# Weight loads around the first two expert groups of a two-layer decoder trunk

## What was changed

Three things change. The scaling of the memory in layer 1 moves from ahead of the second group to behind its gathers. Units 0 and 1 of each layer's first two groups hold a quarter of the rows of four experts instead of half of the rows of two, and each is given back by itself. In layer 2, units 6 and 7 of the second group are loaded into the first two `spare` buffers, and no longer take a turn in the ring.

```diff
+AGAIN = [(DEPTH - 1, 1, _n) for _n in SPARE_UNITS[0:2]]
+
 RING = []
 for _l in range(DEPTH):
     RING += [("dense", _l, _u) for _u in DENSE[_l]]
     RING += [("moe", _l, 0, _n) for _n in range(MOE_UNITS) if _n not in SPARE_UNITS]
-    RING += [("moe", _l, _q, _n) for _q in range(1, NQ) for _n in range(MOE_UNITS)]
+    RING += [("moe", _l, _q, _n) for _q in range(1, NQ) for _n in range(MOE_UNITS) if (_l, _q, _n) not in AGAIN]
...
             def ring_load(l, q, n):
+                if (l, q, n) in AGAIN:
+                    i = SPARE_UNITS.index(n)
+                    sp.wait_ge(*used(first, l * NQ, n + 1))
+                    alone(sp)
+                    sp.dma_start(by_expert(spare[i]), expert_rows(l, q, n)).then_inc(spare_in[i], 16)
+                    return
                 i = RING_AT["moe", l, q, n]
                 slot_free(i)
+                if q < 2 and n < 2:
+
+                    w = a["exp_w1"][l][four(QUAD, q * QUAD)].rearrange("e (p c) n -> p e (c n)", p=P)
+                    sp.dma_start(ring[:, i % SLOTS, :].rearrange("p (e n) -> p e n", e=QUAD),
+                                 w[:, :, n * 1024:(n + 1) * 1024]).then_inc(landed[i % SLOTS], 16)
+                    return
...
-                if gates_known:
-                    gates_known()
+                if meanwhile:
+                    meanwhile()
                 v.tensor_tensor(SELG, SEL, my_gates, ALU.mult).then_inc(s.selg_ready, 1)
...
+                def next_memory():
+
+                    dve.wait_ge(gain_in, at(gain_in, 1, 16))
+                    gain_memT(1)
+                    dve.wait_ge(params_in, at(params_in, 1, 16 * N_PARAMS))
+
...
                 for q in range(NQ):
-                    if l == 0 and q == 1:
-
-                        dve.wait_ge(gain_in, at(gain_in, 1, 16))
-                        gain_memT(1)
-                        dve.wait_ge(params_in, at(params_in, 1, 16 * N_PARAMS))
-                    quad(l, q, l * NQ + q, first, gates_known=gates_and_passes if q == 0 else None, shifts=shifts,
+                    quad(l, q, l * NQ + q, first, meanwhile=gates_and_passes if q == 0 else next_memory if l == 0 and q == 1 else None, shifts=shifts,
...
+                    elif (l, q, i) in AGAIN:
+                        k = SPARE_UNITS.index(i)
+                        pe.wait_ge(spare_in[k], at(spare_in[k], l, 32))
+                        u = spare[k]
...
-                    if i % 2 == 0:
+                    by_rows = s is first and q < 2 and i < 2
+                    if by_rows:
+
+                        landed_unit(i, 512)
+                        rows = ring[:, RING_AT["moe", l, q, i] % SLOTS, :].rearrange("p (e c n) -> p e c n", e=QUAD, n=512)
+                    elif i % 2 == 0:
                         u = landed_rows(i // 4, i % 4 // 2, 512)
...
-                            last = mm(bank[B_UP[i // 4]][r, :], XG[:, k, r], u[e][:, k % 4, :],
+                            last = mm(bank[B_UP[i // 4]][r, :], XG[:, k, r], rows[:, e, c, :] if by_rows else u[e][:, k % 4, :],
                                       start=k == 0, stop=k == KC - 1)
-                    if i % 2 == 1:
+                    if by_rows:
+                        last.then_inc(s.units_used, 1)
+                    elif i % 2 == 1:
                         last.then_inc(s.units_used, 2)
```

More of the change, by code:

```diff
@@ L1051, in select_first, with quad @@
                 select_tile(0).then_inc(sel_begun, 1)
-            def quad(l, q, n, s, gates_known=None, shifts=None, between=None):
+            def quad(l, q, n, s, meanwhile=None, shifts=None, between=None):
                 n_steps = [0]
```

## The computation

```python
for l in range(DEPTH):                        # DEPTH = 2
    x = x + mix @ w_out[l]                    # three token mixers
    h = rmsnorm(x, norm2_g[l])
    m = rmsnorm(mem, mem_norm_g[l])           # 256 x 1024, gain differs by layer
    x = x + memory_cross_attention(h, m, ...)
    h = rmsnorm(x, norm3_g[l])
    # top-1 of 4 groups, top-2 of 8 experts in it; 32 experts, FF = 512
    x = x + hierarchical_moe(h, ...)          # (silu(xb @ w1[e]) * (xb @ w3[e])) @ w2[e], gated
```

## Where the time went without the edit

| | |
|---|---|
| median of 3 runs | 1419.18 us |
| the profiled execution | 1417.12 us |
| its span | 1415.3 us |
| TensorE matmuls busy | 1139.6 us (81%) |
| VectorE busy | 330.6 us (23%) |
| ScalarE busy | 199.0 us (14%) |
| bytes moved by DMA | 478.00 MB, 338 GB/s over the span |
| chain that ended last | PE 53%, DMA 38%, DVE 4% |
| loads of expert units | 176 of 2048 KB, 10 of 1024 KB |

### Profiler output for the unedited kernel

One profiled execution on the slowest core, in us unless ns is written; L12 is line 12 of the kernel. 1 busy time (PEld: TensorE's weight loads), 2 busy tenths in 40 slices (PEclk: granted clock), 3 DMA queues, 4 the chain that ended last, 5 costly groups with the idle time before them and its releaser, 6 DMA issues.

```text
span 1415.3 us, 14469 instructions
## 1 busy us (share of the span) xinstructions
PE 1139.6 (81%) x5946; PEld 558.2 (39%) x5946; DVE 330.6 (23%) x867; ACT 199.0 (14%) x460; POOL 45.9 (3%) x87
## 2 busy tenths in 40 slices
PE   8999999996868686766869999999966757566566
PEld 5775455542323232222315776555312213122121
DVE  2116544142011110101102286224201101011011
ACT  3024303110101000000002252231000000000000
POOL 1010001000000000000001100100000000000000
PEclk9999999998989898888989999999988888888888
DMA  9663373489999999999999354546999999999998
GB/s 375 226 238 119 111 283 142 153 316 395 426 424 428 424 426 427 425 428 427 427 421 380 119 179 185 226 154 219 404 427 427 427 428 425 428 427 428 427 428 330
DMA packets 93942, 478.00 MB, mean 338 GB/s; under 512 B 4438, under 2 KB 11054, under 8 KB 45230
## 3 DMA queue, kind: packets, MB, share of 16 engines
q1 hardware_dynamic: 92951, 475.25, 82.6%
q10 hardware_dynamic: 919, 1.74, 0.3%
HBM read 475.92 MB, written 1.05 MB: 337 GB/s over the span
## 4 chain that ended last, share of the span: by engine, by line
PE 53%; DMA 38%; DVE 4%; SPq 1%; issue 1%; ACT 1%; POOL 0%; DVEq 0%; ACTq 0%; POOLq 0%
PE bank L1524 51%; DMA ring<-exp_w 37%; PE bank L1531 2%; DMA conv_mem<-memT 1%; SPq L590 1%; SPq L592 1%; DMA X<-x 0%; DVE fox_ssd L1259 0%; DVE proj_ht L1087 0%; DVE X L1097 0%; DVE Y L1413 0%; DVE Y L1350 0%; DVE Y L1345 0%; DVE keys_values L1016 0%; DVE proj_ht L1011 0%
## 5 line engine op out<-in xcount | busy, mean ns | idle before, releaser
L1524 PE MATMUL bank<-ring,proj_ht 128*32 128x512 f32 (+3 forms) x3408 | 584.1, 679 | 213.1 <-DMA ring<-exp_w 204.5
L1524 PEld LDWEIGHTS bank<-ring,proj_ht 128*32 128x32 f32 (+1 forms) x3408 | 204.6, 137 | 533.3 <-issue 498.7
L1097 DVE TENSOR_TENSOR X<-X,bank 128x512 f32<-128x512 f32 x64 | 44.0, 687 | 294.5 <-PE bank L1524 294.5
L1524 PE MATMUL bank<-ring,H 128*128 128x512 f32 x256 | 112.5, 593 | 0.0
L1524 PE MATMUL bank<-proj_ht,H 128*128 128x128 f32 x512 | 74.7, 299 | 30.8 <-DVE proj_ht L1042 24.3
L1524 PEld LDWEIGHTS bank<-proj_ht,H 128*128 128x128 f32 x512 | 65.5, 204 | 68.6 <-DVE proj_ht L1042 34.3
L1087 DVE SCALAR_TENSOR_TENSOR proj_ht<-Y,bank 128x512 f32<-128x512 f32 x16 | 17.0, 1065 | 279.0 <-PE bank L1524 279.0
L1524 PEld LDWEIGHTS bank<-ring,H 128*128 128x128 f32 x256 | 48.0, 190 | 55.8 <-issue 55.0
L1524 PE MATMUL bank<-fox_ssd,proj_ht 128*128 128x512 f32 (+1 forms) x160 | 66.7, 602 | 3.6 <-ACT fox_ssd L795 2.2
L1524 PE MATMUL bank<-ahead,conv_mem 128*128 128x512 f32 x128 | 56.6, 595 | 1.7 <-DVE keys_values L1016 1.7
L1524 PE MATMUL bank<-ring,conv_mem 128*128 128x512 f32 x128 | 56.5, 594 | 0.0
(11 more groups left out here) (214 smaller groups left out, 785.9 us busy)
## 6 DMA issues: line engine op xcount, KB each, us to landing
ring<-exp_w SPq DMA_DIRECT2D x176, 2048.0 KB, 19.8
ring<-w_in SPq DMA_DIRECT2D x8, 2048.0 KB, 18.8
ring<-exp_w SPq DMA_DIRECT2D x10, 1024.0 KB, 16.6
ring<-xa_wkv SPq DMA_DIRECT2D x4, 2048.0 KB, 7.9
ring<-w_out SPq DMA_DIRECT2D x4, 2048.0 KB, 7.7
ring<-xa_wq SPq DMA_DIRECT2D x4, 2048.0 KB, 7.6
ring<-xa_wo SPq DMA_DIRECT2D x4, 2048.0 KB, 7.6
ahead<-xa_wkv SPq DMA_DIRECT2D x4, 2048.0 KB, 23.1
```

Of the source, the lines that this page charges most:

```text
L1097: v.tensor_tensor(x, x, bank[scatter_bank(s, q, i)][:, :], ALU.add).then_inc(s.x_added, 1)
L1524: return nc.tensor.matmul(dst, lhsT, rhs, start=start, stop=stop)
```

## Timing with the edit

New time over old: 0.9968, so close to no change.

The kernel after takes 1413.06 us (median of 9 runs, 1411.85 to 1415.2) against 1419.04 us before (median of 9, 1416.06 to 1420.03). The ratio is 0.9968, with a 95% interval of 0.9959 to 0.9977: 4.5 us less by the ratio (3.3 to 5.8), 6.0 us by the medians. The profiled execution took 1415.2 us, the slowest of its nine, and its span is 1413.4 us; that of before took 1417.12 us, one of the quicker ones. So this pair of traces differs by only 1.9 us, less than the medians do, and its absolute times are to be read with that in mind.

A forecast was written before the change was run, and what follows sets the result against it. The prediction took the kernel to be bound by the weight stream past the first expert group. Gaps worth 3.6 + 2.3 + 1.6 = 7.5 us, off 1419.04 us, led to a forecast of 1411.8 us, range 1408.5 to 1416.5 us.

The forecast's parts named there:

- The stream of expert weights sets the time: Past the first expert group, the weight stream at 429 GB/s bounds the kernel; only filling its gaps wins, 7.5 us.
- The first gaps: Before each layer's first group frees a ring slot: an earlier slot 0 lets the last half unit start, 1.8 us each.
- The second gaps: After each layer's second group starts: moved scaling gains 2.3 us in layer 1, two spare-buffer units 1.6 us in layer 2.
- wait 9.63 us for the memory: Layer 1, ahead of the second group's selection: VectorE was said to wait 9.63 us for transposed memory, then scale for 2.29 us.
- the 8 us that were expected: Layer 1: with the scaling behind the gathers, the second group was to start some 8 us sooner, more than its gap.
- All four gaps lie on the path: Both layers: the stream sets the pace up to each layer's end, so all gaps count, 7.5 us in sum.
- The strongest way to the other side: Eight units with 4 KB rows stream at four fifths rate, costing 10 us: about 1422 us; slower had chance 0.04.

## Afterwards

### Why the time fell in the range and three of the steps did not hold

The forecast was 1411.8 us (1408.5 to 1416.5), from a gain of 7.5 us, which gives 1411.7 by its own sum; 1413.06 us was measured, against 1419.04 before. The time lies in the range, but the gain was overstated: 4.5 us by the ratio (3.3 to 5.8), 6.0 by the medians. "Faster by over 0.3%" had been given a chance of 0.80; the ratio of 0.9968 (0.9959 to 0.9977) is 0.32% and its interval lies on both sides of that line.

**The stream of expert weights sets the time, and the change wins by filling its gaps: right, and the main cause.** With the same 478.00 MB and the same 427 to 429 GB/s in the steady part, the stream of the expert parts lost bytes before mainly in four places: ahead of and behind each layer's first group. The change filled 178 GB/s to 434 in one and 252 to 414 in another, and raised the other two from about 50 to about 120. Measured from the start of each layer's expert part, the profiled stream was 3.5 us ahead behind the gaps of layer 1 and 2.4 us behind those of layer 2. Each part of the change, put in alone, filled gaps and made the kernel faster: the moved scaling by 1.7 us, the rows of four experts by 3.7, the spare buffers by 2.5, all clear of noise.

**The first gaps were to give 1.8 us each, 3.6 in all: mis-sized, they gave about 1.4.** The last half unit (1 MB, the last load of the first group) did start 1.6 us earlier (983.85 instead of 985.46 us). At the same start, the kernel that only loads by rows of four experts was 0.37 MB or 0.9 us ahead in layer 1 behind the first gap. In layer 2 the stream of the kernel after ran at 159 GB/s over 980 to 988 us instead of 73, which is 1.6 us of bytes, and then at 410 instead of 424 GB/s over 988 to 1018 us, which gives 1.0 us back; some 0.5 us stayed. The kernel before:

```profile
980.00:988.00 8.00, 7.85 (x70) 4.44 (x73) 1.96 (x8) 0.31 (x2) 0.00 (x0) 1.00 0.26 73
...
988.00:1018.00 30.00, 27.20 (x218) 10.30 (x214) 8.41 (x22) 2.73 (x5) 0.00 (x0) 1.00 1.01 424
```

and the kernel after:

```profile
980.00:988.00 8.00, 7.85 (x71) 4.55 (x74) 1.96 (x9) 0.31 (x2) 0.00 (x0) 1.00 0.46 159
988.00:989.00 1.00, 1.00 (x12) 0.26 (x8) 0.86 (x5) 0.00 (x0) 0.00 (x0) 1.00 0.80 238
988.00:1018.00 30.00, 27.20 (x203) 9.46 (x195) 8.10 (x21) 2.73 (x5) 0.00 (x0) 0.94 1.00 410
```

The step left out that a stream which starts earlier also runs out earlier: the half unit and the next unit were under way while slots 2 and 3 still came free together, 5.6 us after the issue before. There are two smaller holes, at 988 to 989 us (238 GB/s), where the half unit ends and the unit issued 1.7 us behind it takes over, and at 994 to 996 us (328 GB/s). When slots 2 and 3 were given back one by one as well, the second hole went (416 GB/s), but the ratio was 0.9964 against 0.9968, no gain clear of noise. How much each hole costs was not isolated.

**The second gaps were credited to the moved scaling (2.3 us) and to the spare buffers (1.6 us): the gaps were sized about right, but neither part was needed to fill its gap.** The moved scaling alone filled the gap at 342 to 346 us to 434 GB/s (ratio 0.9988), and the spare buffers alone brought 1018 to 1024 us to 423 GB/s (0.9982). But the rows of four experts alone, which were credited with the first gaps only, filled both (405 and 425 GB/s), with VectorE still waiting for the memory, and gave 0.9974 (0.9964 to 0.9984) where the whole change gave 0.9968. In the second group, too, unit 0's slot comes free a step earlier: the load that waits for it went out at 340.30 instead of 343.44 us. So the parts overlap: alone they save 1.7, 3.7 and 2.5 us by the ratio, 7.9 together, and in one kernel 4.5. In the trace of the whole change the second gaps gave 2.5 us of bytes in layer 1 (between 340 and 360 us) and 1.7 in layer 2 (between 1018 and 1100 us), 4.2 where 3.9 was forecast; the sum was too high because of the first gaps. One row was also misread: VectorE did not wait 9.63 us for the memory, which is the load's whole time from issue to landing, but sat idle for 5.47 us. Nothing in the sum rests on it, and the second group's first product did start 7.6 us sooner, counted from the layer's start (327.19 - 294.40 us against 333.61 - 293.18), near the 8 us that were expected.

**"All four gaps lie on the path" was too simple for layer 1.** A load has landed only when the last of its 16 parts has. In the profiled execution of before, the last load of layer 1's experts landed at 732.63 + 14.60 = 747.23 us (its chain of waits), and after at 747.31 us, although the stream was 0.89 MB or 2.1 us ahead. With the start 1.2 us later, layer 1 brought in 1.1 of its 3.5 us. It is this landing that sets the pace of what follows: in all six traces layer 2's first gather product starts 232.3 us after it (979.50 - 747.23 us before, 979.60 - 747.31 after; the six differ by 0.02 us), whatever the bytes were. The chain before:

```profile
732.63 14.60 DMA ring<-exp_w
```

after, and with the rows alone, the scaling alone, the spare buffers alone, and rows for units 2 and 3:

```profile
732.15 15.15 DMA ring<-exp_w
```
```profile
730.64 15.16 DMA ring<-exp_w
```
```profile
732.37 14.23 DMA ring<-exp_w
```
```profile
733.42 14.45 DMA ring<-exp_w
```
```profile
731.39 15.16 DMA ring<-exp_w
```

Where the parts of a load land apart is in the records of the 16 completions of each load, counted here from the traces (the load at 747 us is one of 1 MB, the others are of 2 MB; us between the first and the last of them, for the same load in each kernel; the times at the top are those of the kernel before):

```
                          load at 345   at 361   at 658   at 747
before                        2.0         1.4      3.3      3.9
whole change                  3.5         3.5      4.8      6.2
scaling alone                 1.8         1.8      3.1      4.5
rows alone                    3.3         2.7      4.1      5.5
spare buffers alone           2.4         1.5      3.3      3.8
rows for units 2, 3 too       3.3         3.2      4.4      5.8
```

The gains over the kernel before, in us from the start of each layer's experts: the bytes ahead (at 630 and 1100 us), the last expert load's landing ahead, and the time by the ratio with its interval:

```
                          layer 1             layer 2             landings   kernel
                          bytes   landing     bytes   landing     together   measured
whole change               3.5      1.1        2.4      2.0          3.2      4.5 (3.3 to 5.8)
scaling alone              2.6      1.8        0.1      0.4          2.2      1.7 (0.4 to 3.0)
rows alone                 3.2      1.4        2.2      1.9          3.4      3.7 (2.3 to 5.1)
spare buffers alone       -0.1     -0.1        1.9      2.4          2.4      2.5 (1.3 to 3.8)
rows for units 2, 3 too    3.5      1.7        2.4      2.4          4.1      5.1 (3.1 to 6.9)
```

Four kernels that fill layer 1's gap, in one execution each, land their last load 1.1 to 1.8 us earlier while their bytes are 2.6 to 3.5 us ahead, and in all four the parts of that load land further apart than before; the one that leaves layer 1 alone has the spread of before. In the whole change the first part of that load landed 3.5 us earlier, as much as the bytes say, and the last one 1.1. In layer 2 there is little or no such discount: the last load landed 1.9 to 2.4 us earlier for 1.9 to 2.4 us of bytes. Added over both layers, the landings lie in the interval of the measured time, or 0.1 us below it for the whole change; the bytes (5.8, 2.7, 5.3, 1.8 and 5.9 us) lie in it or up to 0.2 us above. The times alone can't tell the two apart. That the bytes of the whole change come close to the 6.0 us of its medians is in part chance, since this pair of traces lost over 2 us of them in layer 1.

That fits a reading in which a gap, though it loses bytes, lets the engine that is behind catch up, so that filling it is worth less than its bytes. Across the gap of 342 to 346 us the spread fell from 2.0 to 1.4 us in the kernel before and from 2.4 to 1.5 with the spare buffers alone, which leave this gap open, and stayed at 1.8, 3.3 and 3.5 us in the three kernels whose moved scaling fills it. It isn't all of it: the three kernels with rows of four experts come to this gap with a spread of 3.3 to 3.5 us already, the other three with 1.8 to 2.4, and whether the shorter rows or the filled first gap does that was not separated. No run made one engine late on purpose. That the last landing gained less than the bytes, and that it sets the start of layer 2, is in the traces; why is a reading and not shown, and what puts an engine behind stays open. The Trainium skill, page "DMA: Bandwidth & Descriptors", section "Why a DMA increments its semaphore by 16 and not by 1", says that each engine that takes part adds one when its own data has landed, and that only the full 16 mean that all of it has. The 16 completions of the load that ends layer 1's experts, 3.8 to 6.2 us apart in the six traces, agree with it.

**The strongest way to the other side, rows of 4 KB that stream slower, did not come.** The rows alone made the kernel faster. They do cost a little: in a full stream a packet of 4 KB took 159 ns (median, kernel after, 985 to 1100 us) where one of 8 KB took 309, so two short ones take 3% longer than a long one. In the kernel with 16 such units the ones of layer 2's second group landed 4.95 to 5.01 us apart, the units of 8 KB rows 4.9 us. That is 0.1 us a unit, far from the 1.2 us a unit that this way needed.

### What to carry to other kernels

When a stream of loads sets the time, list the stretches in which it runs below its steady rate and give each a size in bytes, measured from the same event in both kernels. Then ask of every part of a change which of these stretches it reaches, not only the one it is meant for: parts that fill the same gap don't add, and the finest change here (giving a slot back one step earlier) reached all four, and alone gave 3.7 us where the whole change gave 4.5. Check also whether an earlier start only moves the hole to the next slot that isn't free, and whether the load that is waited for lands as much earlier as the bytes say.

### What the runs showed of the hardware that was not expected

The 16 parts of a 2 MB load landed 1.4 us apart at 361 us and 3.3 us apart at 658 us in the kernel before, and 3.5 and 4.8 us apart in the kernel after; those of the 1 MB load at 747 us landed 3.9 and 6.2 us apart. In both kernels the difference grew in steps of 0.4 to 1.5 us at a few loads, and between them, while the stream was full, it stayed level or fell by about 0.3 us at most. In the kernel before it fell at the gap of 342 to 346 us, from 2.0 to 1.4 us.
